# Splitting the weight stream of a hybrid decoder layer over two DMA queues from the 50th chunk on

### What is the reference?

```python
xn = rms_norm(x, norm_pre_mix)
q, k, v, gb, gc, hc = split_proj(xn @ w_in)        # w_in: 2048 x 4608
a = sliding_window_attention(q, k, v, sinks, rel_bias)
c = gb * causal_conv(gc * hc, conv_w)
x = x + rms_norm(concat([a, c]) @ w_out, norm_post_mix)          # w_out: 2048 x 2048
h = rms_norm(x, norm_pre_ffn)
y = x + rms_norm((silu(h @ w_gate) * (h @ w_up)) @ w_down, norm_post_ffn)
# w_gate, w_up: 2048 x 5632, w_down: 5632 x 2048
```

### Which lines change?

Chunks 49, 51, 53, ... 191 (72 of the 192) are asked for by ACT on its own queue; the sync engine skips them and asks for the others as before. The conditions for an ask are the same. `ask_behind(last)` makes ACT ask for all its chunks whose slots are free once chunk `last` is used; it is called at seven points of ACT's program, and within it ACT waits for each slot in turn.

```diff
+SHARED_FROM = 49
...
+        def by_act(c):
+
+            return c >= SHARED_FROM and c % 2 == 1
+
...
                 for c in range(CHUNKS):
                     if c == ASK_PREV:
                         sp.dma_start(x_q[:, 3:GROUPS], x_in[:, 3:GROUPS]).then_inc(x_in_prev, 16)
+                    if by_act(c):
+                        continue
                     if c >= RING:
...
+            asked = [SHARED_FROM]
+
+            def ask_behind(last):
+
+                while asked[0] < min(CHUNKS, last + RING + 1):
+                    c = asked[0]
+                    act.wait_ge(chunk_used, c - RING + 1)
+                    if c - RING in SUMMED:
+                        act.wait_ge(summed, summed_by(c - RING))
+                    if c in NARROW:
+                        n = WIDTH[SET_OF[c]] * QUADS
+                        act.dma_start(ring[:, c % RING, 0:n], narrow[NARROW.index(c)]).then_inc(landed[c % RING], 16)
+                    else:
+                        act.dma_start(ring[:, c % RING], weights[WIDE.index(c)]).then_inc(landed[c % RING], 16)
+                    asked[0] += 2
...
                 load_table(ACT.Sqrt)
 
+                ask_behind(FIRST[S_FF] - SKEW - 1)
                 square_of_sums(S_OUT, N_MIX, A)
...
                     square(N_HP, g, hp[:, g])
+                ask_behind(E_HP - 1)
                 root_of(N_HP, HP_SUM)
...
                 for i, n in enumerate(FF_WIDTHS):
+                    ask_behind(FIRST[S_FF + 2 * i + 1] - 2)
                     for g in OWNS:
                         done(act, S_FF + 2 * i, g)
...
+                    ask_behind(FIRST[S_FF + 2 * i + 2] + LAG - 1)
                     for g in OWNS:
                         act.wait_ge(h_t, 3 * i + g + 1)
...
                 load_table(ACT.Sqrt)
+                ask_behind(CHUNKS)
                 for g in OWNS:
                     square_of_sums(S_DOWN, N_Y, g)
```

### What did one profiled run look like?

One profiled execution on the slowest core, in us unless ns is written; L12 is line 12 of the kernel. 1 busy time (PEld: TensorE's weight loads), 2 busy tenths in 40 slices (PEclk: granted clock), 3 DMA queues, 4 the chain that ended last, 5 costly groups with the idle time before them and its releaser, 6 DMA issues.

```text
span 538.0 us, 11571 instructions; the slowest of 8 cores (7.0 to 538.0 us)
## 1 busy us (share of the span) xinstructions
PE 495.4 (92%) x5351; PEld 182.4 (34%) x5351; DVE 327.2 (61%) x234; ACT 49.7 (9%) x129; POOL 15.2 (3%) x29
## 2 busy tenths in 40 slices
PE   4899999999999999999796998799999999889895
PEld 3453356656533333232131221124333332222221
DVE  1021005302982479399377858759779599999963
ACT  3111013300200330100010010001000010000001
POOL 3000130000100000000000000000000000000000
PEclk9989999999999999999999999999999999999999
DMA  7999999999999979999998999789999999999911
GB/s 285 416 421 373 345 420 415 414 364 325 343 408 412 400 279 421 414 420 420 415 380 315 381 403 390 247 289 376 414 417 420 421 420 421 420 420 422 421 82 62
DMA packets 29616, 199.49 MB, mean 371 GB/s; under 512 B 3515, under 2 KB 3725, under 8 KB 8960
## 3 DMA queue, kind: packets, MB, share of 16 engines
q1 hardware_dynamic: 28368, 195.57, 91.6%
q0 software_dynamic: 1056, 2.96, 1.6%
q10 hardware_dynamic: 144, 0.22, 0.1%
HBM read 197.24 MB, written 1.50 MB: 369 GB/s over the span
## 4 chain that ended last, share of the span: by engine, by line
PE 52%; DMA 44%; DVE 1%; SPq 1%; issue 1%; ACT 0%
PE ps L618 41%; DMA ring<-in_weights 40%; PE ps L613 5%; DMA ring<-in_narrow 4%; PE ps L578 2%; PE ps L532 2%; DVE part_a L875 1%; SPq L336 1%; PE ps L769 0%; PE ps L753 0%; PE ps L758 0%; PE ps L589 0%; PE ps L732 0%; DVE y_sb L1016 0%; DVE zg L860 0%
## 5 line engine op out<-in xcount | busy, mean ns | idle before, releaser
L618 PE MATMUL ps<-ring,xf 128*32 128x512 f32 (+1 forms) x1976 | 203.6, 559 | 19.2 <-DMA ring<-in_weights 16.8
L618 PEld LDWEIGHTS ps<-ring,xf 128*32 128x32 f32 x1976 | 59.7, 109 | 156.6 <-issue 100.0
L618 PE MATMUL ps<-ring,h_op 128*32 128x512 f32 x896 | 100.4, 594 | 7.5 <-DMA ring<-in_weights 7.5
L875 DVE SCALAR_TENSOR_TENSOR part_b<-ring,h_op,part_b 128x2048 f32<-128x2048 f32 x38 | 87.7, 2348 | 6.6 <-DMA ring<-in_weights 6.6
L618 PE MATMUL ps<-ring,xt 128*32 128x256 f32 x1536 | 88.9, 389 | 2.3 <-DMA ring<-in_weights 2.3
L875 DVE SCALAR_TENSOR_TENSOR part_a<-ring,xf,part_a 128x2048 f32<-128x2048 f32 (+1 forms) x36 | 76.2, 2170 | 7.1 <-DMA ring<-in_weights 6.5
L875 DVE SCALAR_TENSOR_TENSOR part_b<-ring,xf,part_b 128x2048 f32<-128x2048 f32 (+1 forms) x34 | 71.8, 2160 | 9.3 <-DMA ring<-in_weights 8.0
L618 PEld LDWEIGHTS ps<-ring,xt 128*32 128x32 f32 x1536 | 49.4, 112 | 38.2 <-issue 5.1
L618 PEld LDWEIGHTS ps<-ring,h_op 128*32 128x32 f32 x896 | 27.0, 109 | 78.7 <-issue 43.7
L618 PE MATMUL ps<-ring,mix 128*32 128x512 f32 x336 | 37.0, 593 | 0.0
L613 PE MATMUL ps<-ring,xt 128*32 128x512 f32 x224 | 28.1, 595 | 0.0
(11 more groups left out here) (141 smaller groups left out, 179.7 us busy)
## 6 DMA issues: line engine op xcount, KB each, us to landing
ring<-in_weights SPq DMA_DIRECT2D x160, 1024.0 KB, 26.6
ring<-in_narrow SPq DMA_DIRECT2D x32, 768.0 KB, 21.3
x_q<-in_x_in SPq DMA_DIRECT2D x1, 1024.0 KB, 19.2
x_q<-in_x_in SPq DMA_DIRECT2D x1, 768.0 KB, 5.1
bias<-bias_rows POOLq DMA_DIRECT2D x2, 384.0 KB, 10.3
gain<-in_gains POOLq DMA_DIRECT2D x1, 768.0 KB, 16.0
out_y_q<-y_sb SPq DMA_DIRECT2D x3, 256.0 KB, 2.0
kc<-in_cache_k POOLq DMA_DIRECT2D x1, 256.0 KB, 6.9
```

The costliest lines, as they stand in the source:

```text
L618: mm = nc.tensor.matmul(acc(s_, g)[GN * j:GN * j + GN], operand(s_, g, k), ring[:, c % RING, at:at + n], start=opens, stop=k == last and n ...
L875: nc.vector.scalar_tensor_tensor(out=into, in0=ring[:, c % RING, 0:n], scalar=x, in1=into, op0=ALU.mult, op1=ALU.add).then_inc(summed, 1)
```

### How fast was the old version?

| what | us |
|---|---|
| time, median of 3 (lowest, highest) | 537.27 (537.15, 539.31) |
| time of the profiled execution | 539.79 |
| its span, core 1 (the slowest) | 538.0 |
| spans of cores 3, 5, 7 | 507.9, 508.4, 509.5 |
| core 1: PE, DVE, ACT busy | 495.4 (92%), 327.2 (61%), 49.7 (9%) |
| core 1: chain that ended last, by engine | PE 52%, DMA 44%, DVE 1%, SPq 1% |
| core 1: HBM traffic over the span | 369 GB/s |
| core 1: queue q1 (the sync engine's weights), MB and share of 16 engines | 195.57 MB, 91.6% |

### What did the forecast say?

The prediction took core 1, bound by its transfers from about 236 us, to set the time. With the stream's sum unchanged and 1 us added in all, 537.3 + 1 = 538.3 us, 8 times in 10 between 520 and 546 us.

### What happened to the run time?

The kernel now needs 2.0% more time.

| | before | after |
|---|---|---|
| time, median (lowest, highest) | 538.29 (537.15, 539.89) | 548.88 (546.89, 553.09) |
| ratio, 95% interval | | 1.0199 (1.0138 to 1.0260) |
| core 1, profiled execution | 538.0 | 548.5 |
| cores 3, 5, 7, profiled execution | 507.9, 508.4, 509.5 | 517.9, 518.5, 516.5 |
| last weight chunk landed, core 1 / core 3 | 526.1 / 495.9 | 533.7 / 502.1 |

The kernel became about 2% slower, and every working core ends 7 to 10.5 us later. Executions that ran more than 1.5% above the fastest of the same kernel are left out of the ratios and medians of this document. The page of core 1 after: slices of busy tenths (PE, DMA), GB/s of each slice, the queues, and what the asks took to land.

A forecast was written before the change was run, and what follows sets the result against it.

The forecast's parts named there:

- A late ask by ACT hides behind 29.6 us of queue: 0 to 2 us.: On core 1, chunks land 29.6 us after their ask, so asks that ACT makes late cost only 0 to 2 us.
- It removes no byte and allows no earlier ask, so the sum of the stream stays.: Core 1's weight stream: moving 72 asks to a second queue leaves its sum, and likely its slow stretches, unchanged: 0 us.
- At the end the last even chunks land nearer to their odd neighbours; TensorE's last part starts up to 2.5 us later; I take 1 us in all.: End of the stream: two queues share the engines, TensorE's last 9.65 us can start up to 2.5 us later; total 1 us.
- The rival for slower: ACT held before its work at six ends of gate and up sets, 12.6 us, giving 550 us; slower by over 0.5%: 0.30.
- The rival for faster: One queue starves core 1's engines; with two, core 1 nears the others' 508 us; faster by over 0.5%: 0.28.

The follow-up runs named there:

- a second comparison: The changed kernel itself, measured again beside other kernels and against the kernel before: ratio 1.0134, core 1 at 545.8 us (538.5 before).
- the two late asks alone: Against the kernel before, ACT asks only for chunks 61 and 63, as late as in the change: ratio 0.9981, slowest core 538.2 us.
- asks on time: The changed kernel with two more points at which ACT asks, inside the chain between mixer and gate: ratio 1.0007, slowest core 539.5 us.
- ACT until chunk 147: The changed kernel, but the sync engine asks for all chunks from 148 on: ratios 1.0017 and 1.0109, slowest core 538.7 and 539.5 us.

### Why was the prediction wrong?

**The forecast and the outcome.** I forecast 538.3 us, between 520 and 546, and gave "within 0.5%" the best chance. Measured were 548.88 us, 2.0% or 10.6 us over before (interval 1.4 to 2.6%), and 1.3% or 7.2 us (0.4 to 2.3%) in a second comparison.

**Main cause: two queues that are out of step, and stay so until the stream ends.** Core 1 is the slowest core and the "tail" is the time from the last landing to TensorE's last weight product. The DMA engines serve both queues side by side: near the end a chunk of either queue landed every 5.0 us, where one queue had landed one every 2.5 us. Once one queue is some chunks behind, it stays behind: on core 1 odd chunks took 30.0 us from ask to landing and even ones 22.6 us, until the end. TensorE takes chunks strictly in order, so it goes by the late queue, while the slots of the other's chunks are held. When the stream ends, TensorE has more left to do: 7.8 us on core 1 and 8.8 us on core 3 after the last landing, against 4.9 us before. On core 3 the sum closes: 3.9 us of tail and a last landing 6.2 us later, as with the two late asks alone, make up its 10 us. The part that the shift alone costs was isolated: with ACT asking only in the down projection, the last 44 chunks, with no late ask of ACT's and no ask changed ahead, the kernel took 1.0112 times as long (1.0077 to 1.0147), the slowest core ended 6.9 us later, and the tail was 11.0 us (there the odd chunks were ahead, by 11 us, so the shift was larger than in the change). Conversely, with ACT asking for chunks 49 to 67 only, the ratio was 1.0002 and the tail 4.9 us.

The time isn't lost at the very end; the tail is where it shows. With ACT asking only in the down projection, core 5 used chunk 96 at 291.0 us (290.8 before), chunk 147, which the new queue's first chunks had passed, at 399.3 (392.4) and the last one at 508.1 (501.4; the trace before is from another chip). TensorE fell behind when the queues parted and stayed behind by the same amount, since the stream goes on at its full rate in the wrong order.

**What brought the queues out of step in the change.** ACT asked for chunks 61 and 63 14.3 and 12.0 us after their slots were free, as its next asking point lay behind its work on hp. With two more asking points in that chain, and both queues kept to the end, the ratio fell to 1.0007 (0.9966 to 1.0048), and on cores 3, 5 and 7, where odd and even chunks then took 29.4 and 27.6 us from ask to landing, the tail to 6.1 to 6.4 us. Core 1 doesn't fit so well: its one trace of that kernel, 2.5 us above its median, still has a tail of 8.6 us. A late ask isn't the only way: a queue that opens while the other has a backlog passes it, and with the opening at chunk 69, where no ask is late, the ratio was 1.0128.

**"A late ask by ACT hides behind 29.6 us of queue: 0 to 2 us."** True of core 1 alone: with only these two asks late, core 1 ended at 538.2 us (538.8 before). It failed on the other working cores, which have no such backlog and ended 4 to 5 us later (of the 7 to 10 us that the change cost them), and it left out that a late ask shifts one queue against the other for the rest of the stream. On core 1 the delay by itself cost nothing.

**"It removes no byte and allows no earlier ask, so the sum of the stream stays."** This step put the end of the stream at 0 us, and it failed: core 1's last chunk landed at 533.7 us, and at 529.5 in a second trace, against 526.1 before. The sum of bytes stays, but the order in which they land doesn't. When ACT's queue opened on core 1, chunk 49 landed at 155.4 us, ahead of 46 (169.5), 47 (174.5) and 48 (180.7), which had been asked for earlier; TensorE idled and the transfers fell to 145 GB/s between 175 and 200 us. (The Trainium skill, DMA: Bandwidth & Descriptors, section Queues, rings and completion order, says that each DMA engine goes round-robin between the queues that have work for it, a packet at a time; the trace agrees, with 9.4 us from ask to landing for chunk 49 and 38.4 us for chunk 50.) That this overtaking is what delayed the last landing is not shown: with ACT asking for chunks 49 to 67 only, chunk 48 landed at 170.2 us, the last chunk at 527.4, and the ratio was 1.0002.

**"At the end the last even chunks land nearer to their odd neighbours; TensorE's last part starts up to 2.5 us later; I take 1 us in all."** This is the term that failed by its size. The right place and nearly the right mechanism, but I took the shift between the queues to be at most one chunk. It was 7.5 us on core 1, three chunks, and the part of TensorE's work behind the last landing grew by 2.9 us on core 1 and 3.9 us on core 3.

**The rival for slower: ACT held in its own full queue, 2.10 us an issue.** It did not happen. ACT's issues took 0.33 us in the median. The outcome lay near this rival's 550 us by another route; that is luck.

**The rival for faster: one queue starves core 1's DMA engines.** The kernel before had issues of up to 8.3 us on core 1; after the change none of the sync engine's behind chunk 49 took more than 0.33 us, and core 1 still ended 30 us behind core 3. What sets core 1 apart in the traces is one of the sixteen shares of each chunk, which landed up to 24 us behind the other fifteen before and up to 30 us after. The second queue didn't end that (8 us in the median, 12 before). (The Trainium skill, same page, section Issuing engines are not separate DMA queues: transfers started from several engines "will ultimately run on the same 16 DMA engines and interleave with each other", and only issue time is saved. The trace agrees: issues fell from 2.1 to 0.33 us, and the last chunk landed no sooner.)

**What stays open.** Of core 1's 7.2 to 10.6 us, the longer tail is 2.9 us in both traces. The rest is a later last landing, 7.6 us in one trace and 3.4 in the other, whose cause stays open. A candidate that no run isolates is how far the new queue's first chunks held up chunk 48 on core 1, which differs between executions: where it landed at 161 and 170 us (asks on time; ACT for 49 to 67 only), the last chunk landed at 526.4 and 527.4 us; where it landed at 179 to 184 us (the change twice; ACT until chunk 147), at 529.5 to 533.7 us. Those are five single executions, and the kernel before ranges from 533 to 544 us on this core by itself. With one queue from chunk 148 on, the ratio was 1.0017 in one comparison and 1.0109 in another, so how much is left when only the end is put right isn't settled. Why one share lags on one core was not tried.

### What carries over to other kernels?

A second queue for one in-order stream added no bandwidth here, where the DMA engines were full at 419 GB/s with one; it adds a second order, and the consumer goes by whichever queue is behind. No split in these runs gained anything. If such a stream has to be split, let both issuers ask on time, open the second queue while the first has little under way, and look at ask-to-landing of both queues near the end: 27.6 and 29.4 us went with about 1.5 us more on the cores whose shares land together, and 7 to 11 us apart on the slowest core with 1 to 2% more time. A wait of an issuer that also computes is paid where its next asking point lies, so follow each slot's release through its program, on the cores without a backlog as well as on the slowest.

### What did the runs show of the hardware?

- One of the sixteen shares of a chunk lagged on a single core of the chip (core 1 on one chip, core 3 on another), by 12 us in the median and up to 24 us in the kernel before, and by up to 33 us in the others. By the medians that core ended 24 to 34 us after the others in every kernel. On core 3 before, the 16th share came at most 1.6 us after the 15th.
- Long issues were a sign of a full queue and not a cost: 2.1 us in the median and up to 5.9 us on core 3 before, from 427 to 467 us and at 420 GB/s, and 0.33 us on both queues once they shared the chunks.
- A hole in the transfers was given back on the core with the lagging share, where with one queue behind it being 8 us behind at chunk 48 had shrunk to 1.3 us at the end of the same trace (0.6 us by the medians), and not on the others, where 2.0 MB not moved meant 4 to 5 us at the end.
- A shift between two full queues didn't decay: on core 3 odd chunks took about 30.2 us and even ones about 21 us from ask to landing over the last 20 chunks.
